# Decode feed-forward in threads of its own with two buffer sets, its conv taps on three engines; up-weight casts and first residual tiles issued later

## The diff under test

Two parts. In the last block, the decode part of the feed-forward leaves the turns of the main thread: ScalarE, VectorE and GpSimd each get a thread n for it, due just after the main one. It has two buffer sets, for even pairs in RA and for odd pairs in XC and GS. The first tap with the bias is an activation on ScalarE; the other two taps stay on VectorE for the gelu half and go to GpSimd, as two scalings and two additions, for the other half. The products of the halo columns are one instruction in place of two. At the start, the 44 casts of up weights are issued from block 2 on in place of block 0, over 2 units of schedule in place of 2.8; the first output-projection tiles wait for tile 15 in place of 11, and the first four residual tiles (XM) for tile 15 in place of 3.

```diff
     SFO = flat(RV)[:, 352:704].rearrange("p (c g w) -> p c g w", c=44, g=4)
-    UD = [flat(RA)[:, 0:104], flat(RA)[:, 104:208]]
-    ACD = [flat(RA)[:, 208:310], flat(RA)[:, 312:414]]
-    GD = flat(RA)[:, 416:518]
+    def places(j):
+        if j % 2 == 0:
+            A = flat(RA)
+            return ([A[:, 0:104], A[:, 104:208]], [A[:, 208:312], A[:, 312:416]], A[:, 416:520],
+                    [[A[:, 520 + 104 * (2 * i + t):622 + 104 * (2 * i + t)] for t in range(2)] for i in range(2)])
+        return ([XC[0][:, 0:104], XC[0][:, 104:208]], [XC[0][:, 208:312], XC[0][:, 312:416]], GS[:, 0:104],
+                [[XC[1][:, 104 * (2 * i + t):104 * (2 * i + t) + 102] for t in range(2)] for i in range(2)])
+    def UD(j, isb):
+        return places(j)[0][isb]
+    def ACDX(j, isb):
+        return places(j)[1][isb]
+    def ACD(j, isb):
+        return ACDX(j, isb)[:, 0:102]
+    def GDX(j):
+        return places(j)[2]
+    def GD(j):
+        return GDX(j)[:, 0:102]
+    def TAP(j, isb, t):
+        return places(j)[3][isb][t]
...
                 p = bank[("up", k, ii)]
+                if k == NOWN - 1:
+                    act.acopy(UHP[:, ch, :], PS(p)[:, 510:512]).then_inc(*uhp.next(ii))
                 act.act(AC[:], PS(p)[:, :], AF.Identity, scale=CST[:, C_FCW + ch * 3 + 2:C_FCW + ch * 3 + 3],
                         bias=CST[:, C_FCB + ch:C_FCB + ch + 1]).then_inc(*fid.next((k, ii)))
-                if k == NOWN - 1:
-                    act.acopy(UHP[:, ch, :], PS(p)[:, 510:512]).then_inc(*uhp.next(ii))
-                    yield here
-                    d_up(j, isb, ii)
                 if not isb and j:
...
             act.act(GF[j % 2][:], GF[j % 2][:], AF.Tanh, scale=GC1 * GC2).then_inc(*fth.next((k, j)))
-            if k == NOWN - 1:
-                act.wait_ge(*ddve.at(("dg", j)))
-                act.act(GD, GD, AF.Tanh, scale=GC1 * GC2).then_inc(*dact.next(("dth", j)))
-        def d_up(j, isb, ii):
+        def d_tanh(j):
+            act.wait_ge(*ddve.at(("dg", j)))
+            act.act(GD(j), GD(j), AF.Tanh, scale=GC1 * GC2).then_inc(*dact.next(("dth", j)))
+        def d_up(here, j, isb, ii):
+            yield here
             act.wait_ge(*wfu.at(nwf[(NOWN - 1, "u", ii)]))
             act.wait_ge(*ddve.at(("dvs", 3)))
-            if j:
-                act.wait_ge(*d_conv_done(ii - 2))
-                act.wait_ge(*dpool.at(("dsfo", ii - 2)))
-            U = UD[isb]
+            if j >= 2:
+                act.wait_ge(*d_conv_done(ii - 4))
+                act.wait_ge(*dpool.at(("dsfo", ii - 4)))
+            elif j == 1:
+                act.wait_ge(*ddve.at("dcatr"))
+                act.wait_ge(*cat.at((NBLK - 1, 3)))
+            U = UD(j, isb)
             p = bank[("dup", ii)]
...
             act.acopy(U[:, 72:104], PS(p)[:, 64:96]).then_inc(*dact.next(("dui", ii)))
+            ch = j + 22 * isb
+            w = lambda t: CST[:, C_FCW + ch * 3 + t:C_FCW + ch * 3 + t + 1]
+            yield here
+            act.wait_ge(*dact.at(("dui", ii)))
+            act.wait_ge(*dpool.at(("dsfi", ii)))
+            if j >= 2:
+                act.wait_ge(*ddve.at(("dht", j - 2)))
+            act.act(ACD(j, isb), U[:, 2:104], AF.Identity, scale=w(2), bias=CST[:, C_FCB + ch:C_FCB + ch + 1]).then_inc(
+                *dact.next(("dtap", ii)))
             if isb:
+                yield here
                 act.wait_ge(*d_conv_done(ii - 1))
-                if j:
-                    act.wait_ge(*ddve.at(("dht", j - 1)))
-                act.act(GD, ACD[0], AF.Square).then_inc(*dact.next(("dsq", j)))
+                act.act(GD(j), ACD(j, 0), AF.Square).then_inc(*dact.next(("dsq", j)))
...
+        def n_thread():
+            for ii in range(2 * NPAIR):
+                here = due_f(NOWN - 1, fidx[("u", ii)]) + 0.01
+                yield from d_up(here, ii // 2, ii % 2, ii)
+                if ii % 2 == 0 and ii:
+                    yield here
+                    d_tanh(ii // 2 - 1)
+            yield due_f(NOWN - 1, fidx[("d", 0, 0)])
+            d_tanh(NPAIR - 1)
...
         return dict(z=z_thread, x=x_thread, k=k_thread, r=r_thread, g=g_thread, q=q_thread, c=c_thread, e=e_thread,
-                    a=a_thread, f=f_thread)
+                    a=a_thread, f=f_thread, n=n_thread)
...
-        return ddve.at(("dconvf", ii))
-    def d_conv(e, alter_stt, ii):
-        j, isb = ii // 2, ii % 2
-        ch = j + 22 * isb
-        w = lambda t: CST[:, C_FCW + ch * 3 + t:C_FCW + ch * 3 + t + 1]
-        U, out = UD[isb], ACD[isb]
-        e.wait_ge(*dact.at(("dui", ii)))
-        e.wait_ge(*dpool.at(("dsfi", ii)))
-        if j:
-            e.wait_ge(*ddve.at(("dht" if isb else "dg", j - 1)))
-            e.wait_ge(*dpool.at(("dmul", j - 1)))
-        alter_stt(0, out, U[:, 2:104], w(2), CST[:, C_FCB + ch:C_FCB + ch + 1])
-        alter_stt(1, out, U[:, 1:103], w(1), out)
-        return e.stt(out, U[:, 0:102], w(0), out, ALU.mult, ALU.add)
+        return (dpool if ii % 2 else ddve).at(("dconvf", ii))
...
                 dve.wait_ge(*fid.at((k, ii)))
-                if last:
-                    dve.wait_ge(*uhp.at(ii))
                 alter_stt(AC[:, 1:512], p[:, 0:511], w(1), AC[:, 1:512], ALU.mult, ALU.add)
                 dve.stt(AC[:, 2:512], p[:, 0:510], w(0), AC[:, 2:512], ALU.mult, ALU.add).then_inc(*fc.next((k, ii)))
-                if last:
-                    yield here
-                    d_conv(dve, alter_tap, ii).then_inc(*ddve.next(("dconvf", ii)))
             if u == ("d", 0, 0):
...
             dve.stt(G[:], G[:], 1.0 / GC1, ACA[j % 2][:], ALU.add, ALU.mult).then_inc(*fg.next((k, j)))
-            if k == NOWN - 1:
-                dve.wait_ge(*dact.at(("dsq", j)))
-                dve.stt(GD, GD, 1.0 / GC1, ACD[0], ALU.add, ALU.mult).then_inc(*ddve.next(("dg", j)))
+        def d_conv(j):
+            ii = 2 * j
+            A, U = ACD(j, 0), UD(j, 0)
+            w = lambda t: CST[:, C_FCW + j * 3 + t:C_FCW + j * 3 + t + 1]
+            dve.wait_ge(*dact.at(("dtap", ii)))
+            alter_stt(A, U[:, 1:103], w(1), A, ALU.mult, ALU.add)
+            dve.stt(A, U[:, 0:102], w(0), A, ALU.mult, ALU.add).then_inc(*ddve.next(("dconvf", ii)))
+        def d_cube(j):
+            dve.wait_ge(*dact.at(("dsq", j)))
+            dve.stt(GD(j), GD(j), 1.0 / GC1, ACD(j, 0), ALU.add, ALU.mult).then_inc(*ddve.next(("dg", j)))
...
             dve.stt(HT[:, j, :], GF[j % 2][:], 1.0, ACB[j % 2][:], ALU.add, ALU.mult).then_inc(*fht.next((k, j)))
-            if k == NOWN - 1:
-                dve.wait_ge(*dact.at(("dth", j)))
-                dve.wait_ge(*dpool.at(("dmul", j)))
-                own = lambda T: T[:, 0:72].rearrange("p (g w) -> p g w", g=4)[:, :, 0:16]
-                dve.stt(HTD[:, j, 0:64].rearrange("p (g w) -> p g w", g=4), own(GD), 1.0, own(ACD[1]), ALU.add, ALU.mult)
-                for t in range(2):
-                    m = dve.stt(HTD[:, j, 64:80].rearrange("p (g w) -> p g w", g=8)[:, :, t], GD[:, 72 + t:102:4], 1.0,
-                                ACD[1][:, 72 + t:102:4], ALU.add, ALU.mult)
-                m.then_inc(*ddve.next(("dht", j)))
+        def d_hidden(j):
+            dve.wait_ge(*dact.at(("dth", j)))
+            dve.wait_ge(*dpool.at(("dmul", j)))
+            own = lambda T: T[:, 0:72].rearrange("p (g w) -> p g w", g=4)[:, :, 0:16]
+            halo = lambda T: T[:, 72:104].rearrange("p (g w) -> p g w", g=8)[:, :, 0:2]
+            dve.stt(HTD[:, j, 0:64].rearrange("p (g w) -> p g w", g=4), own(GDX(j)), 1.0, own(ACDX(j, 1)), ALU.add, ALU.mult)
+            dve.stt(HTD[:, j, 64:80].rearrange("p (g w) -> p g w", g=8), halo(GDX(j)), 1.0, halo(ACDX(j, 1)), ALU.add,
+                    ALU.mult).then_inc(*ddve.next(("dht", j)))
...
-        def alter_tap(t, out, x, w, add):
-            m = dve.ts(out, x, w, add, ALU.mult, ALU.add) if t == 0 else dve.stt(out, x, w, add, ALU.mult, ALU.add)
-            m.then_inc(*dchain.next())
-            dve.wait_ge(*dchain.now())
...
+        def n_thread():
+            for j in range(NPAIR + 1):
+                here = due_f(NOWN - 1, fidx[("u", 2 * min(j, NPAIR - 1) + 1)]) + 0.01
+                if j < NPAIR:
+                    yield here
+                    d_conv(j)
+                    yield here
+                    d_cube(j)
+                if j:
+                    yield here
+                    d_hidden(j - 1)
...
         return dict(z=z_thread, x=x_thread, t=t_thread, k=k_thread, r=r_thread, g=g_thread, q=q_thread, c=c_thread,
-                    e=e_thread, a=a_thread, f=f_thread)
+                    e=e_thread, a=a_thread, f=f_thread, n=n_thread)
...
             if w < 5:
-                pool.wait_ge(*xnt.at(11))
+                pool.wait_ge(*xnt.at(15))
             else:
...
                 j, isb = ii // 2, ii % 2
-                if last:
-                    ch = j + 22 * isb
-                    ud = UD[isb][:, 0:72].rearrange("p (g w) -> p g w", g=4)
```

(56 more changed lines are left out.)

## The program it belongs to

```python
def layer(x, pos, past..., p):                      # prompt 4 x 8192 rows, decode 32 x 16 rows over 2048 cached keys
    xn = rmsnorm(x, norm_mix_g)
    proj = xn @ w_in                                # c_q | c_kv | k_rope | rg_x | rg_gate
    q = rmsnorm(c_q) @ w_uq; q_lat = q_nope @ w_uk  # 8 heads
    o_lat = softmax over block-causal keys (chunks of 64) of all_ckv, all_krope
    o_mla = o_lat @ w_uv
    o_rg = linear_scan(a, u, h0) * gelu(rg_gate)    # gated recurrence over a conv of width 4
    x = x + concat(o_mla, o_rg) @ w_out
    # gated ConvFFN
    up = rmsnorm(x, norm_ffn_g) @ w_ffn_up          # 1024 -> 2 * 2816
    upc, new_ff_buf = causal_dwconv(up, ff_buf, w_ffn_conv, b_ffn_conv)     # width 3
    x = x + (gelu(upc[..., :2816]) * upc[..., 2816:]) @ w_ffn_down
    return x, c_kv, k_rope, h[:, -1], new_rg_buf, new_ff_buf
# then a last rmsnorm of x; the prompt and the decode rows go through the same layer
```

## Baseline

| | |
|---|---|
| measured time, median of 3 | 3163.49 us (3155.21 to 3384.33) |
| profiled execution | 3161.68 us, span 3160.6 us |
| busy: PE / DVE / ACT / POOL | 86% / 62% / 69% / 26% of the span |
| 0 to 50 us: PE busy, DMA share | 17.00 us, 1.00 |
| 50 to 100 us: PE busy, DMA share | 22.27 us, 0.83 |
| 150 to 200 us: PE busy, DMA share | 28.25 us, 0.98 |
| 200 to 250 us: PE busy, DMA share | 25.01 us, 0.97 |
| 300 to 400 us: PE busy, DMA share | 84.54 us, 0.55 |
| first tap of the decode conv on DVE, 128x102, x44 | mean 325 ns |
| multiply of the decode halves on POOL, 128x102, x22 | mean 716 ns |

### Its profile

The page is one execution under the profiler, slowest core; times in us unless marked ns, Lnnn a source line. Parts: engine busy times, 40 slices in busy tenths (PEclk is TensorE's granted clock), DMA queues, the critical chain, the costliest instruction groups (busy, mean ns, idle before and its releaser), DMA issues.

```text
span 3160.6 us, 57724 instructions; the slowest of 8 cores (3119.2 to 3160.6 us)
## 1 busy us (share of the span) xinstructions
PE 2720.1 (86%) x15848; PEld 1461.9 (46%) x15848; DVE 1965.9 (62%) x2960; ACT 2165.1 (69%) x3172; POOL 832.6 (26%) x1611
## 2 busy tenths in 40 slices
PE   4557888978898899889998999999998899997767
PEld 2223433643364345544564445644455444465336
DVE  4757888657756885487745676366651456414993
ACT  3547676656756886588866988688985698863441
POOL 4343343323213331223212231122310222101331
PEclk9879999989999999999999999999999999998877
DMA  9796556874356555645556555655456665553223
GB/s 180 149 180 150 153 122 165 190 214 118 114 144 194 144 154 147 198 133 171 140 152 189 141 162 144 185 170 142 142 143 137 181 158 148 146 153 125 74 64 98
DMA packets 327445, 475.19 MB, mean 150 GB/s; under 512 B 112544, under 2 KB 141536, under 8 KB 326304
## 3 DMA queue, kind: packets, MB, share of 16 engines
q1 hardware_dynamic: 310432, 442.56, 50.4%
q0 software_dynamic: 16704, 28.94, 6.9%
HBM read 441.63 MB, written 70.20 MB: 162 GB/s over the span
## 4 chain that ended last, share of the span: by engine, by line
PE 56%; DVE 14%; issue 11%; ACT 10%; DMA 4%; POOL 3%; SPq 1%; DVEq 1%; ACTq 0%; POOLq 0%
PE PS L134 54%; ACT PT L144 4%; DVE ACB L162 2%; DVE ACA L162 2%; DVE XC L162 2%; DMA kn_s<-KP 1%; PE PS L137 1%; ACT ACB L144 1%; DVE DEN L170 1%; DVE RA L162 1%; ACT L144 1%; ACT GF L144 1%; POOL ACB L167 1%; DMA XM<-xp 1%; ACT RA L144 1%
## 5 line engine op out<-in xcount | busy, mean ns | idle before, releaser
L144 ACT ACTIVATE PT<-PS 128x1024 bf16<-128x1024 f32 (+2 forms) x1152 | 1100.5, 991 | 371.6 <-PE PS L134 365.7
L134 PE MATMUL PS<-QT,KX 128*128 128x512 bf16 (+3 forms) x2304 | 670.4, 373 | 103.5 <-ACT PT L144 100.2
L134 PE MATMUL PS<-XN2T,WF 128*128 128x512 bf16 x2816 | 685.0, 390 | 58.3 <-ACT RA L147 22.0
L134 PE MATMUL PS<-PT,VS 128*128 128x512 bf16 (+3 forms) x2304 | 672.4, 374 | 31.4 <-POOL PT L157 13.9
L134 PEld LDWEIGHTS PS<-XN2T,WF 128*128 128x128 bf16 x2816 | 271.4, 100 | 408.4 <-issue 140.0
L167 POOL TENSOR_TENSOR ACB<-ACB,ACA 128x512 f32<-128x512 f32 x176 | 266.5, 1514 | 610.4 <-DVE ACB L162 599.1
L134 PEld LDWEIGHTS PS<-QT,KX 128*128 128x128 bf16 x2304 | 209.3, 98 | 345.1 <-issue 179.9
L162 DVE SCALAR_TENSOR_TENSOR ACB<-PS,CST,ACB 128x511 f32<-128x511 f32 x352 | 262.9, 747 | 161.5 <-ACT ACB L144 141.2
L134 PE MATMUL PS<-WF,HT 128*128 128x256 bf16 x2816 | 355.6, 278 | 0.0
L134 PEld LDWEIGHTS PS<-PT,VS 128*128 128x128 bf16 x2304 | 218.6, 98 | 294.5 <-issue 69.5
L162 DVE SCALAR_TENSOR_TENSOR ACA<-PS,CST,ACA 128x511 f32<-128x511 f32 x352 | 262.6, 746 | 89.0 <-ACT ACA L144 66.6
(11 more groups left out here) (196 smaller groups left out, 3597.4 us busy)
## 6 DMA issues: line engine op xcount, KB each, us to landing
WF<-wup_s SPq DMA_DIRECT2D x352, 256.0 KB, 2.9
VS<-vs_s SPq DMA_DIRECT2D x288, 256.0 KB, 3.1
KX<-kn_s SPq DMA_DIRECT2D x288, 128.0 KB, 3.1
KX<-kr_s SPq DMA_DIRECT2D x288, 128.0 KB, 3.3
WF<-wdn_s SPq DMA_DIRECT2D x140, 256.0 KB, 3.0
XT<-xp SPq DMA_DIRECT2D x60, 512.0 KB, 5.7
XM<-xp SPq DMA_DIRECT2D x36, 512.0 KB, 9.6
WR<-wrgx_s SPq DMA_DIRECT2D x64, 256.0 KB, 4.4
```

Of the source, the lines that this page charges most:

```text
L134: return self.queue.matmul(out, lhsT, rhs, start=start, stop=stop)
L144: return self.queue.activation(out=out, in_=in_, func=func, **kw)
```

## Expected

VectorE was taken to bound the last block's feed-forward, and DMA bandwidth only partly the start. From 3163 us, 30 us (feed-forward) and 12 us (start) were subtracted, giving 3121 us, range 3083 to 3155 us.

## Timing with the edit

Faster: a run takes 0.62% less time than it did.

| | before | after |
|---|---|---|
| median of the runs | 3163.49 us | 3142.34 us (3136.86 to 3143.49) |
| ratio to before, with its 95% interval | | 0.9938 [0.9921, 0.9955] |
| profiled execution, span | 3161.68, 3160.6 us | 3137.19, 3136.1 us |
| mean of the eight cores' spans | 3145.0 us | 3126.6 us |
| last input of the last feed-forward to its last hidden tile, mean of eight cores | 184.6 us | 167.9 us |

The change makes the kernel 0.6% faster, by the ratio about 19.6 us of the forecast 42 (the medians of all runs are 21.2 us apart). Runs in which one half of the chip ran at a lower clock are left out of all ratios. The last feed-forward gives 16.7 us; it is measured from the start of the last XN2T tile (the last normalised input) to the start of the last HT tile (the last hidden tile).

A forecast was written before the change was run, and what follows sets the result against it.

The forecast's parts named there:

- 30 us from the last feed-forward: Last block's feed-forward: each up-projection pair falls from 8.0 to about 6.5 us, counted as 22 x 1.4 = 30 us.
- 12 us from the start: Kernel start: later casts and residual tiles relieve the DMA engines, 80 to 100% busy, for a gain of 12 us.
- That VectorE was the limit: Last block's feed-forward: VectorE bounds it, busy 145.3 of 159 us, while TensorE is busy 114.1 us.
- About 2.4 us: Last feed-forward, per pair: two first taps, the second half's two remaining taps and one halo product leave VectorE, about 2.4 us.
- The merged halo product: Last feed-forward, per pair: one of three small halo products leaves VectorE, counted within the about 2.4 us.
- The allowance for GpSimd's new operations: Last feed-forward, per pair: four more GpSimd operations, estimated 2.3 us, slow VectorE's work; 0.5 to 0.9 us given back.
- a pair would take 6.5 us: Last feed-forward: a pair takes about 6.5 us after VectorE's relief; TensorE at its clock would need 5.7 us.
- some sixteen casts: Kernel start: some sixteen casts of about 2 us engine time each leave the first two blocks, 32 us of DMA time.
- The buffer sets: Last block's decode part: the second buffer set removes waits mostly inside the sum already counted; no separate gain.
- The way to the other side: Main gate multiply waits behind GpSimd's decode taps, pair 8.5 us; late casts delay first up-projections some 15 us; 3190 us total.

## Looking back

### Why the forecast had the right sign and twice the size

The forecast was 3121 us, 42 us faster: 30 us from the last feed-forward and 12 us from the start. The measured time is 3142.34 us, a ratio of 0.9938 [0.9921, 0.9955], about 19.6 us; it lies inside the range of 3083 to 3155 us, but the forecast gain is more than twice the measured one. The stage of the last feed-forward, from its last input to its last hidden tile, gave 16.7 us of its 30, and the start gave nothing of its 12. Three steps failed: the price of the taps that were taken off VectorE, the wait that VectorE got in their place, and the start.

**The main cause of the gain is the work taken off VectorE in the last feed-forward.** The decode part's conv taps (the first taps on ScalarE, the second half's other taps on GpSimd) no longer stand in VectorE's order. With the change to the decode part alone the ratio is 0.9943 [0.9923, 0.9964], as with the whole change, and the stage takes 167.9 us in place of 184.6 us. With the new threads and both buffer sets kept and all decode taps put back on VectorE the stage takes 182.6 us and the ratio is 0.9981 [0.9970, 0.9992]. So the moved taps carry about 15 of the 17 us. That VectorE was the limit was forecast, and it was right: it was busy 91% of the stage.

**The step that failed first: "About 2.4 us" of VectorE time off each pair.** This was the sum of the taps and a halo product that leave VectorE; less 0.5 to 0.9 us for GpSimd's new work beside it, a pair (two halves of 128 channels, 8.0 us before) was to take about 6.5 us, which the sum has as 22 x 1.4 = 30 us. From 2940 to 3060 us VectorE's busy time fell by 1.09 us per pair (7.28 to 6.19 us). The forecast took away the second half's two taps at 1.6 us, their price beside GpSimd's multiply of the main halves. But that price belongs to the place in the order and not to the half: once the second half's taps were gone, the first half's stood beside the multiply, and two taps that had cost 0.76 us cost 1.62 us. What went was the cheap pair. With GpSimd's multiply cut to 16 of 512 columns, the other products left out, the taps fell to 0.32 us each and the stage from 167.9 to 149.7 us. The merged halo product saved 0.01 us, since the three small products had already overlapped. By the mean durations the taps' cost on VectorE fell from 2.81 to 1.46 us, 1.35 us in place of the 2.25 us taken for them. The allowance for GpSimd's new operations was too large: the hidden product of the main part rose by 0.10 us (685 to 786 ns), and the cube, the step of the gelu that writes GF, took 0.68 us as before in 15 of 16 cases. These two errors partly cancel, which is luck.

The Trainium skill, SBUF — State Buffer, section "Who interferes with whom", states that a VectorE instruction with two inputs in SBUF contends with a GpSimd instruction that reads SBUF, and that one with a single SBUF input, outside its two-port modes, doesn't. The traces agree for the taps on SBUF tiles, two of which took 1.62 us beside the multiply and 0.76 us without it. The main taps, with one input in PSUM, took 0.74 to 0.75 us each on the mean in every run, alone and beside GpSimd's operations of 102 columns; none of them ran beside the wide multiply in the stretches read, so for that the second half stays unshown.

**The step that was left out: a new wait.** With less to do, VectorE came early to the main taps of the second half and waited 0.85 us per pair for their first tap on ScalarE, which stood behind a square that itself waits for VectorE. VectorE's idle time per pair rose from 0.71 to 1.17 us, where the forecast had left it as it was. It said that a pair would take 6.5 us because VectorE and TensorE need no more; the pair took 7.36 us. So of the 0.9 us missing per pair about 0.4 us is busy time and about 0.5 us is idle time. With the square moved behind that first tap the pair took 6.52 us, the stage 149.8 us and the kernel 3120.51 us against 3152.15 us for the kernel before, a ratio of 0.9894 [0.9863, 0.9924]: the forecast 6.5 us came when the wait was gone, with the taps as dear as ever. With either cost alone taken away the stage is 18 us shorter, more than the 13 us that were missed there.

**The start: forecast 12 us, measured nothing.** The forecast had some sixteen casts leave the first two blocks, which end at about 160 us, and halved their 32 us of DMA time because "the start is only partly bound by bandwidth". In the changed kernel seven to nine left (9 to 11 casts issued by 160 us in place of 18), and even the part that was counted didn't last. With the later casts and residual tiles alone the kernel took 3153.1 us against 3152.15 us, a ratio of 0.9996 [0.9984, 1.0007]. In the changed kernel tile 7 of the normalised input is begun 9 us sooner (156.8 against 166.0 us, mean of eight cores) and the first up-projection's tap 7 us sooner; then the first block's feed-forward takes 194 us in place of 171 us, and at the second block's the lead is 1.6 us. The casts weren't removed but put where that feed-forward shares the DMA engines with them and waits for their output: eleven in place of six are issued after 430 us, a store issued among them took 15 to 20 us to land where it took 2 to 9 us, and the first load of the second half of the up weights, which needs all 22 casts of that half, was issued at 485 us in place of 468 us. The pause in the middle of this feed-forward grew from 28 to 48 us, 20 of the 23 us that were lost. Which of the three moved waits does it, and what the other order at the start adds, wasn't tried apart.

**The buffer sets.** The forecast held their waits to be mostly inside the sum. With one buffer set for all pairs, and the taps on three engines, the stage took 172.5 us, so the second set and its order bring 4.6 us, about a quarter of the stage's gain. It isn't shown that waits for buffers are what they save: with one set GpSimd's multiply fell beside the cube of the main part, which took 1.75 us in place of 0.75 us on the mean, and VectorE was busy 6.48 us per pair in place of 6.19 us, though it waited less. The 4.6 us don't add up with the 15 us of the taps to 17 us: each is the loss when one is taken away.

**The way to the other side** was GpSimd holding the main multiply behind its decode taps, with pairs of 8.5 us, and late casts that hold up the first up-projections by 15 us. The first didn't come: the multiply began 0.15 us after the main taps had ended (3000.76 and 3000.91 us), ahead of GpSimd's decode taps. The second came in the middle of the first feed-forward, where it took back the lead and no more.

### What to carry to other kernels

Price an instruction that is to be removed by its place, not by its name: if its cost comes from a neighbour on another engine, whatever moves up beside that neighbour inherits it. When the limiting engine gets lighter, walk one period of the order and ask what it will wait for next; here one instruction in front of another on ScalarE held back about as much as the whole change had brought. Work put off at the start of a kernel is worth only what the later stage, which needs its result, doesn't pay back: look when the last piece of it is issued, and what else is in flight then.

### What the runs showed of the hardware that was not expected

A VectorE instruction of 102 columns with its inputs in SBUF took 0.32 to 0.33 us without GpSimd's multiply of 512 columns and 1.2 us beside it (1.34 us in the kernel with the square moved); the second of two such taps was free of it. With all taps on VectorE, a first tap issued at 3007.19 us, 0.06 us ahead of a GpSimd multiply, took 1.39 us where the same instruction took 0.33 us at 3004.40 us. So it was enough to start at nearly the same time. That first tap reads a single tile in SBUF; why it is held up as well, and in which mode it runs, no run shows.

Which of the two is held isn't told by their starts. The changed kernel's taps began 0.23 us ahead of the multiply (3000.68 and 3000.91 us) and were held, and the multiply kept its 1.27 us. With the square moved, the cube of 512 columns, with both inputs in SBUF, began 0.23 us ahead (3000.13 and 3000.36 us) and kept its 0.68 us, and the multiply took 1.58 us. With one buffer set the cube began 0.08 us behind the multiply and took 1.75 us.

The granted clock of the stage, a mean over TensorE's two levels of 1.2 and 2.4 GHz, differed between cores of the same kernel (0.76 to 0.89 before, from 2940 to 3060 us) and was 0.90 to 1.00 in nearly all traces of kernels with the new threads. No pair time followed it: in the trace of the kernel with the decode change alone, cores 4 and 5 had 0.81 in the stage and took 167.9 and 168.1 us for it, and core 1 took 167.7 us at 0.97. What raises it wasn't tried apart.
